# The mixer's output gate is multiplied into the output weights by GpSimd during the second projection, and the residual is formed in one pass

### Which function is being tuned?

```python
def second_block(x, ...):
    sh1, sc1, gt1, sh2, sc2, gt2 = jnp.split(mod[:, None, :], N_MOD, axis=-1)
    ...
    mix_l, mix_c = token_mixer(h_lat, h_ctx, w_in, ..., w_out, not last)
    x = layer_norm_affine(ALPHA * x + gt1 * mix_l, ln1_g, ln1_b)
    h2 = modulate(layer_norm(x), sh2, sc2)
    ffn_l = expert_choice_ffn(h2, router_w, exp_w_gate, exp_w_up, exp_w_down)
    x = layer_norm_affine(ALPHA * x + gt2 * ffn_l, ln2_g, ln2_b)

def token_mixer(...):
    ...
    out_l = jnp.concatenate([att_l, rw_out_l], axis=-1) @ w_out
```

### What was edited?

GpSimd packs `gt1` and stores it as a row of 1024 values to a scratch in HBM before the first block's second attention, and loads it back, spread over all partitions (`gaterow`), before the neighbour sums. After the neighbour sums of groups 9, 10, 11 and 12 it multiplies a quarter of the output weights each (128 partitions x 2048 values, in place in the ring) by that row. TensorE's spread of `gt1`, ScalarE's copy of it and `grow` go away; the mixed rows wait for the four multiplications instead. VectorE forms the residual of a tile with one instruction out of PSUM in place of two. In the diff, `U_OUT2` is the first unit of the output weights and `rep2` repeats the row over the four blocks of the quarter.

```diff
-    ("grow", D, RWPOST, ROUTE), ("tokrow", 512, ROUTE, EXPERTS), ("grow2", D, OUT2, EXPERTS),
+    ("gaterow", D, PROJ2, QTURN), ("tokrow", 512, ROUTE, EXPERTS), ("grow2", D, OUT2, EXPERTS),
...
+        gate_dram = nc.dram_tensor("gate_scratch", (1, D), F32, kind="Internal").ap()
...
                     turn_y(1)
-                    needs(pe, ("vn", 11))
-                    for c in range(8):
-                        mm = pe.matmul(bank(6 + c // 4, (c % 4) * P, P), mod[:, 16 + c, 0:1].broadcast_to([P, P]), ident,
-                                       start=True, stop=True)
-                    mm.then_inc(stage("gt1_rep"), 1)
...
             pe.wait_ge(sem("rw_out"), 1)
-            for n in range(2):
-                unit_wait(pe, U_OUT2 + n)
+            pe.wait_ge(sem("weights_gated"), 4)
             mixed(0, 0)
-            pe.wait_ge(*after("gt1_ready"))
+            needs(pe, ("vn", 11))
             bonus(2)
...
-            act.wait_ge(*after("gt1_rep"))
-            act.activation(T("grow"), PS[:, 6 * BANK:8 * BANK], ACT.Copy).then_inc(stage("gt1_ready"), 1)
             squared(2)
...
-            dve.wait_ge(*after("gt1_ready"))
             dve.wait_ge(sem("ln1_loaded"), 32)
             for i, t in enumerate(TILES):
                 x = x2[:, t, :]
                 dve.wait_ge(sem("y_done"), 4 + i + 1)
-                link(dve.tensor_tensor(xn[:, t, :], PS[:, t * 1024:t * 1024 + 1024], T("grow"), ALU.mult))
-                link(dve.scalar_tensor_tensor(out=x, in0=x, scalar=ALPHA, in1=xn[:, t, :], op0=ALU.mult, op1=ALU.add))
+                link(dve.scalar_tensor_tensor(out=x, in0=x, scalar=ALPHA, in1=PS[:, t * 1024:t * 1024 + 1024],
+                                              op0=ALU.mult, op1=ALU.add))
...
+            pool.tensor_copy(gate_col, mod[:, 16:24, 0]).then_inc(sem("gate_packed"), 1)
+            pool.wait_ge(sem("gate_packed"), 1)
+            pool.dma_start(gate_dram[0, :].rearrange("(p c) -> p c", p=P), gate_col).then_inc(sem("gate_saved"), 16)
             att_pool(pool, "mla", mgate)
...
             pool.memset(T("raw"), 0.0).then_inc(sem("raw_clear"), 1)
+            pool.wait_ge(sem("gate_saved"), 16)
+            pool.dma_start(T("gaterow"), gate_dram.broadcast_to([P, D])).then_inc(sem("gate_rows"), 16)
             for i in range(14):
...
                 pool.tensor_tensor(nbr[:, i % 2, lo:770], r[:, lo:770], r[:, lo + 2:772], ALU.add)\
                     .then_inc(sem("nbr_ready"), 1)
+                if 9 <= i < 13:
+                    n, k = (i - 9) // 2, (i - 9) % 2 * 4
+                    pool.wait_ge(sem("gate_rows"), 16)
+                    unit_wait(pool, U_OUT2 + n)
+                    weights = unit(U_OUT2 + n)[:, k:k + 4, :].rearrange("p k (c m) -> p k c m", c=4)
+                    gate_row = T("gaterow").rearrange("p (m c) -> p c m", c=KT)[:, 4 * n:4 * n + 4, :]
+                    pool.tensor_tensor(weights, weights, rep2(gate_row, 4), ALU.mult)\
+                        .then_inc(sem("weights_gated"), 1)
```

More of the change, by code:

```diff
@@ L226 @@
     "pe_stage": (
-        "bonus0 bonus1 gt1_rep bonus2 bonus3 gt2_rep aff_turned rank_turned ").split(),
+        "bonus0 bonus1 bonus2 bonus3 gt2_rep aff_turned rank_turned ").split(),
 }
@@ L384, in program @@
         m8 = small(8)
+        gate_col = small(8)
         ada_sum = small(16).rearrange("p (b c) -> p b c", b=2)
```

### What does the profiler show before the change?

How to read it: one execution, slowest core, us unless ns; L and a number is a source line. 1 busy time by engine, 2 the same in 40 slices (tenths; PEclk the granted TensorE clock), 3 DMA queues, 4 the chain that set the end, 5 groups by cost and what they waited for, 6 DMA issues and landing times.

```text
span 1546.7 us, 31637 instructions
## 1 busy us (share of the span) xinstructions
PE 1415.1 (91%) x13889; PEld 813.2 (53%) x13889; DVE 767.2 (50%) x1449; ACT 402.9 (26%) x906; POOL 201.5 (13%) x228
## 2 busy tenths in 40 slices
PE   7999999999999999968899998974999898898986
PEld 4546566764645545757788886551333232232332
DVE  5987455555236637755676666664132132132124
ACT  3220054632100015534455553110110010010102
POOL 1200013100001111023343352010000000000000
PEclk9999999999999998989999999986999999999998
DMA  7575331401501111000000002653999999999992
GB/s 287 185 255 214 129 124 30 152 1 41 178 28 55 55 54 56 2 2 4 4 4 4 4 5 76 281 196 144 429 426 427 426 428 429 427 425 429 427 428 99
DMA packets 50730, 284.98 MB, mean 184 GB/s; under 512 B 3992, under 2 KB 7320, under 8 KB 37792
## 3 DMA queue, kind: packets, MB, share of 16 engines
q1 hardware_dynamic: 47168, 270.41, 43.3%
q0 software_dynamic: 2704, 10.18, 1.8%
q10 hardware_dynamic: 720, 2.36, 0.4%
HBM read 276.63 MB, written 6.29 MB: 183 GB/s over the span
## 4 chain that ended last, share of the span: by engine, by line
PE 77%; issue 10%; DVE 8%; ACT 3%; POOL 1%; DMA 1%; SPq 0%; DVEq 0%; ACTq 0%; POOLq 0%
PE PS L1400 15%; PE PS L1420 7%; PE PS L742 7%; PE PS L1153 7%; PE PS L1797 4%; PE PS L1738 4%; PE PS L607 3%; PE PS L588 3%; PE PS L1438 3%; PE PS L572 3%; PE PS L1171 2%; PE PS L710 2%; PE PS L704 2%; PE PS L778 2%; PE PS L566 2%
## 5 line engine op out<-in xcount | busy, mean ns | idle before, releaser
L1400 PE MATMUL PS<-arena 128*64 128x512 f32 x304 | 142.0, 617 | 17.6 <-issue 17.6
L1402 PE MATMUL PS<-arena 128*64 128x512 f32 x304 | 142.1, 617 | 0.0
L790 PE MATMUL PS<-arena,ring 128*128 128x512 f32 (+1 forms) x368 | 127.6, 508 | 0.0
L742 PE MATMUL PS<-ring,arena 128*128 128x512 f32 (+1 forms) x256 | 109.0, 583 | 1.9 <-ACT arena L1868 1.9
L1400 PE MATMUL PS<-ring,arena 128*64 128x512 f32 x208 | 99.1, 627 | 10.5 <-issue 9.6
L1153 PE MATMUL PS<-arena 64*64 64x64 f32 x3776 | 94.7, 227 | 13.2 <-DVE arena L1609 3.4
L2577 DVE TENSOR_TENSOR arena<-PS,arena 64x512 f32<-64x512 f32 x32 | 22.1, 690 | 158.8 <-PE PS L1422 158.6
L790 PEld LDWEIGHTS PS<-arena,ring 128*128 128x128 f32 x368 | 69.4, 189 | 58.1 <-issue 54.3
L1402 PE MATMUL PS<-ring,arena 128*64 128x512 f32 x208 | 99.2, 628 | 0.0
L1400 PEld LDWEIGHTS PS<-arena 128*64 128x64 f32 x304 | 41.6, 142 | 105.6 <-issue 105.0
L2640 DVE TENSOR_TENSOR arena<-arena,PS 64x512 f32<-64x512 f32 x32 | 33.5, 1048 | 125.5 <-ACT arena L2144 125.5
(11 more groups left out here) (383 smaller groups left out, 2663.3 us busy)
## 6 DMA issues: line engine op xcount, KB each, us to landing
arena<-exp_w_down SPq DMA_DIRECT2D x20, 2048.0 KB, 35.3
arena<-exp_w_gate SPq DMA_DIRECT2D x19, 2048.0 KB, 31.6
arena<-exp_w_up SPq DMA_DIRECT2D x19, 2048.0 KB, 35.0
ring<-exp_w_gate SPq DMA_DIRECT2D x13, 2048.0 KB, 29.3
ring<-exp_w_up SPq DMA_DIRECT2D x13, 2048.0 KB, 33.9
ring<-w_ada SPq DMA_DIRECT2D x12, 2048.0 KB, 13.0
ring<-exp_w_down SPq DMA_DIRECT2D x12, 2048.0 KB, 36.4
ring<-w_in SPq DMA_DIRECT2D x9, 2048.0 KB, 7.9
```

The lines of the kernel that those rows point to most:

```text
L742: mm = pe.matmul(bank(A, 0, n, (0, rows)), xT[:, k, first + i * P:first + i * P + rows], u[:, k, :], start=(k == 0), stop=(k == KT - 1))
L790: mm = pe.matmul(bank(b, 0, n), u[:, k, (i % 4) * P:(i % 4) * P + P], hT[:, k, t0:t0 + n], start=(k == 0), stop=(k == KT - 1))
L1400: pe.matmul(bank(c, 0, 512, (0, 64)), x, unit(u)[:, k, c * 512:c * 512 + 512], start=(n == 0 and k == 0), stop=(n == 1 and k == 3))
L1402: mm = pe.matmul(bank(c, 0, 512, (64, 128)), x, unit(u + 1)[:, k, c * 512:c * 512 + 512], start=(n == 0 and k == 0), stop=(n == 1 and k == 3))
```

### How fast was the old version?

| what | value |
|---|---|
| median of the runs | 1546.78 us |
| span of the profiled execution | 1546.7 us |
| TensorE busy | 1415.1 us (91%) |
| VectorE busy | 767.2 us (50%) |
| ScalarE busy | 402.9 us (26%) |
| GpSimd busy | 201.5 us (13%) |
| chain that ended last | PE 77%, issue 10%, DVE 8%, ACT 3%, POOL 1% |
| neighbour sums of the 14 groups, first and last start | 448.5 and 574.2 us |
| first instruction of the experts' products (L1400) in the chain | 1067.97 us |

### Did it help?

Run time stayed within half a per cent, up by 0.46%.

The changed kernel took 1552.71 us, the median of nine runs (1549.54 to 1556.17). Nine runs of the kernel before, the three that were known and six more beside the changed one, have a median of 1544.63 us (1541.93 to 1550.09). The ratio is 1.0046, with a 95% interval of 1.0033 to 1.0059: the change costs about 7.1 us (0.0046 x 1544.63), between 5.1 and 9.1. The two medians themselves are 8.1 us apart, which lies within that interval; what follows goes by the ratio.

The account below looks back on a forecast made before the run. It held that the ends of the stages count, not GpSimd's low busy share. The fourth multiplication's 3.7 us less about 1.5 us saved made 2.2 us more, 1549.0 us, with a range of 1544.3 to 1553.5 us.

Parts of the forecast that it names:

- the first three multiplications hide and the fourth does not: Second projection: groups come some 10 us apart, hiding three; the fourth holds VectorE's shift before the reciprocal, moving the chain 3.7 us.
- The sign that gave it away: Kernel before: a VectorE product of 128 columns, begun at 521.07 us, lasted 1.56 us until a GpSimd sum ended.
- the multiplication takes 3.7 us: GpSimd, second projection: 1.7 ns a column from the neighbour sums, so 2048 columns make about 3.7 us, four times.
- its strongest way to a slower time: Strided gate row halves GpSimd's pace: fourth multiplication 7.5 us, sum of group 13 also delayed, 1552.8 us; clearly slower 0.27.
- the chain moves by the length of the multiplication and no more: Group 12, second projection: VectorE stands for the fourth multiplication's length, so the chain to TensorE's awaited reciprocal moves 3.7 us.
- 1.24 us are saved at the last tile: Last tile, router's path: the multiplication by the gate, 1.24 us, goes away; the one-pass residual costs as much as the addition.
- only 0.3 of the spread's 2.05 at the scan's end: Scan's end: TensorE's gate spread took 2.05 us, but VectorE idled only 0.30 before its sum, so about 0.3 saved.
- nothing gives the loss back later: After the second projection: nothing later returns the 3.7 us by which the chain moves.
- slower by more than 0.3%: Whole kernel: the outcome clearly slower than the kernel before, given a chance of 0.27.
- within 0.3%: Whole kernel: 1549 us, just slower but within 0.3% of the kernel before; chance 0.65.

### Why was the prediction right in its direction and short in its size?

The main cause: a GpSimd multiplication of 5.52 us, put between a sum and the VectorE shift that waits for it, holds the shift for its whole length, and the shift is on the chain by way of a reciprocal for which TensorE waits. The stretch from that sum to the attention's first scores grew from 21.52 to 29.42 us. With the same multiplications one group earlier it took 21.32 us, and the kernel 1.0007 of the kernel before; with this one multiplication alone added to the kernel before it took 29.42 us, and the kernel 1.0041. The change as a whole is at 1.0046, 7.1 us.

- That the first three multiplications hide and the fourth does not, because VectorE stands still beside GpSimd. Right. The third holds the shift for 6.18 us too, and VectorE still idles 2.95 us before the next shift can start. The sign that gave it away was one row of the kernel before, a VectorE product of 0.28 us that took 1.56 beside a GpSimd sum. On this the Trainium skill, GPSIMD Engine Reference, section Specifications, says that the two engines share their SBUF interfaces and that VectorE instructions with two SBUF inputs, or in a two-port mode, contend; the trace agrees, with 0.96 us grown to 6.19, and with a one-input reciprocal that kept its 4.94 us beside a multiplication.
- That the multiplication takes 3.7 us, by the pace of the neighbour sums. This term of the sum was mis-sized: it took 5.52 us. Most of the difference could have been read from the kernel before, where GpSimd's products, also of neighbouring values, took 1.28 us for 512 columns (each of twelve between 1.27 and 1.28) and a sum 1.04 (line, shapes, count, then busy us in all and mean ns of one):

```profile
L2777 POOL TENSOR_TENSOR arena<-arena 128x512 f32<-128x512 f32 x12 | 15.3, 1278 | 0.9
L2721 POOL TENSOR_TENSOR arena<-arena 128x512 f32<-128x512 f32 x5 | 5.2, 1041 | 67.0 <-ACTq L930 67.0
```

Four times 1.28 us is 5.1, an estimate from the first of these rows. The gate's row is also read with a step of eight values; no run multiplies by a row without that step, so what the step costs stays open. The prediction had the step as its strongest way to a slower time, with 7.5 us for the multiplication; that did not come. The Trainium skill, GPSIMD Engine Reference, section Performance pitfalls for Q7 kernels, puts a read step of more than 8 bytes at about 1.5 times the cost per element; 1.5 x 3.7 us is 5.6, an estimate by that page. That is near 5.52, but no run here shows that the step is the reason.
- That the chain moves by the length of the multiplication and no more. This failed too, and the sum had no term for it. After the sum, the reciprocal came 5.89 us later (10.11 - 4.22): the first instruction of the shift was held for 5.23 us (6.19 - 0.96), and the second, beside the next neighbour sum, which GpSimd began right behind the multiplication, for 0.67 (1.15 - 0.48). And the scores came 7.90 us later: TensorE stood idle for 6.02 us, its granted clock fell to 0.50, and the first spread of the key norms took 5.48 us and not 3.47. Six products of filling work in that idle time brought the spread to 2.85 us and the scores 2.2 us forward.
- That 1.24 us are saved at the last tile and only 0.3 of the spread's 2.05 at the scan's end. Right: the stretch from the last mixed row to the experts is 1.11 us shorter, the one-pass residual costs 1.23 us, and the scan's end came 0.39 us sooner, since VectorE's own work stood ahead of the sum that starts the mixed rows.
- That nothing gives the loss back later. It holds as far as the times go: 7.90 - 1.11 - 0.39 is 6.4 us, and the measured 5.1 to 9.1 hold it. The attention took 1.5 us more in the changed kernel's profile, but also 1.15 more in the kernel with the multiplications a group earlier, and nothing more where the fourth alone was added, so it does not come from the fourth multiplication. It is longer where the granted clock is lower: 79.43 us at 0.98 in the kernel before and with the fourth alone, 80.6 to 81.8 us at 0.93 to 0.96 in the five kernels with all of the change. Why the lower clock lasted longer in these five stays open.

Sum of the forecast: 3.7 - 1.5 us, 2.2 more than before; by the traces, 5.9 + 2.0 - 1.5. The time came out slower by more than 0.3%, where within 0.3% was held likelier, and by the traces the distance is in two terms: how long VectorE is held, and the clock.

That 1552.71 us lies within the stated range of 1544.3 to 1553.5 is in part luck. The range was built on 1546.78 us, the median of three runs of the kernel before; its nine runs have a median 2.15 us lower, and 1546.78 + 7.1 would be 1553.9. The slower rival's 1552.8 us comes near the measured time by another sum, 7.5 us for the multiplication alone.

### What carries over to other kernels?

Idle time of GpSimd is not free for VectorE: put a long GpSimd instruction where VectorE has as much spare time, or beside work that went on here, as the one-input reciprocal did, and not right behind the instruction whose result VectorE is waiting for. In this kernel the same work one group earlier, or a few us later behind the shift, cost nothing that could be measured. When a delay is put on a chain, count also how long it leaves TensorE idle, because the next products may start at the lower clock. And price a new instruction by rows of the same operation: GpSimd's products took 1.28 us where its sums took 1.04.

### What did the runs show of the hardware that was not expected?

- A VectorE instruction that stands still is entered at its full waiting length: 0.96 us as 6.18 or 6.19 in all four cases of the changed kernel, and in the experiment with the multiplications one group earlier a 128x128 product of 0.28 us as 5.61. Read as busy time it looks like work: VectorE's busy time over the span rose from 767.2 to 785.9 us although it had less to do.
- GpSimd's multiplication hardly suffered: 5.52 us beside standing VectorE instructions, 5.68 beside the reciprocal. But the sum that ran while VectorE was getting on with the shift took 1.76 us in place of 1.04.
- The scan's time differs by some 6 us between executions with the same scan code (282.5 to 288.5 us), with dips of the granted clock in it that come and go. It follows the clock over all seven profiled executions: 282.5 and 282.8 us at a granted 0.98, 286.3 at 0.97, 287.0 to 289.1 at 0.96, 289.6 at 0.95. The measured change of 7.1 us is of that size, so that two profiles alone showed only 2.0.
